# A two-block transformer kernel: rotations and two modulation blocks put between projection tiles, value tiles last, and chunk outputs regrouped by array tile

## The chip, the cores and the metric

One core of a Trainium2 chip runs the whole program. The metric is device time in microseconds (us) of one execution. TensorE is PE in the profile (its weight loads PEld), VectorE DVE, ScalarE ACT, GpSimd POOL and SyncE SP.

## The reference, cut to what matters

The input is 512 image tokens and 256 context tokens of width 1024, in float32. The first block normalises the tokens, scales and shifts them by a modulation vector (`silu(c) @ w_mod + b_mod`), projects them with one matrix `w_in` into the queries, keys and values of three mixers, and merges the mixers' outputs through gates; an expert layer follows. The three mixers are retention (`q_r`, `k_r`, `v_r` and a gate `g_r`, 4 heads of 128), attention in a window (`q_w` of 512 columns, `k_w` and `v_w` of 128) and neighbourhood attention (`q_n`, `k_n`, `v_n`). Queries and image keys of the first two are rotated by position:

```python
x1 * cos - x2 * sin, x1 * sin + x2 * cos
```

The second block has two layers. Each has, among others, gated linear attention with 4 heads (keys of 64 rows, values of 128), worked out in chunks of 128 tokens and in two directions: the output of a chunk is the scores inside it times its values, plus for each direction the queries times a state carried from the chunks before (the first chunk of a direction has none). Its modulation is `silu(c_2) @ mod_w_2[l] + mod_b_2[l]`, of 3 x 1024 columns for each layer l.

## The kernel before, in words

Every engine has its own program, written out by hand in one order, and semaphores join them. All weights come from one stream of 128 x 1024 tiles whose order is a plan (`stream_plan`, L54); SP loads two tiles at a time (1 MB) into a ring of four slots, and asks for the next pair when PE has counted the oldest one as used (`refill`, L675, is that count, hung on the first matmul of a later tile).

A projection weight is split into a high and a low part, and three matmuls are made for each product. ScalarE copies the high part (`high`, L1532) and POOL subtracts it to get the low one (`low`, L2781), each into one of two buffers, so the parts of a tile can be made when PE is through with the tile two places before. ScalarE calls `high` in its own order, ahead of a copy out of PSUM (`evac` with `ahead`, L1580). A tile that follows modulation weights in the plan (`is_modulation`, L144) is put off until `high_again` (L1544).

PSUM has eight banks. Six of them are three groups of 1024 columns, handed out in turn (`group`, L661): a group is written when the engine that reads the group three places before has let it go. The other two, 6 and 7, hold attention outputs.

`project_tile` (L721) makes 128 features of all tokens: 24 matmuls of 512 columns for image tokens, 48 of 384 for all. `project_tokens` (L737) makes values with tokens on the partitions; it takes all three groups before its first matmul. `rotations` (L820) multiplies a query or key tile by a constant matrix in full float32, one matmul of 512 columns, and VectorE's `rope` (L2079) does the rest in three steps: PSUM times sine (which frees the group), tile times cosine, and the sum. `modulation_sums` (L761) adds up 8 weight tiles into one group, 4 matmuls of 256 columns for each tile, two output rows in each of four partition strips; ScalarE copies the rows out (`modulation_rows`, L1551), and `modulation_turn` (L777) turns them into columns with eight transposes.

The order on PE around the change, in the first block:

- retention (L953 to L1015): four `q_r` tiles, four `k_r`, eight rotations, `v_r`, four `g_r`, then scores and values of each head with the modulation sums of blocks 2 to 5 between them
- window (L1009 to L1052): four `q_w` tiles (the norm of the retention outputs between the first and second), `k_w`, `v_w`, five rotations, sums and turn of block 0 of `mod_w_2[0]`, then the attention
- neighbourhood (L1054 to L1075): `v_n`, four `q_n`, four `k_n`, sums and turn of block 1, then the attention.

On POOL, `low(20)` (L2792) makes the low parts of 20 tiles, up to `v_w` counting the two before it; only then comes the end of its stage and the load of the window's sine and cosine tables.

In the second block, `ps = group("Y", l, c)` (L1381) is the output of chunk c in layer l. For each head it makes one matmul on 128 rows (values by scores) and one for each direction on 64 rows (state by queries); heads 0 and 2 have the lower 64 rows and one bank of the group, heads 1 and 3 the upper rows and the other bank. Between the scores of a chunk (`group("A", ...)`) and its output stands a projection tile that fills the time, made by `fill`. VectorE prepares the operands of the next chunk (L2588) and masks the scores (L2640 to L2645).

## Time and profile before

| | us |
|---|---|
| median of three runs | 3071.63 (3069.17 to 3072.55) |
| profiled execution, first to last instruction | 3074.3 |
| PE busy | 2851.9 (93%) |
| VectorE, ScalarE, POOL busy | 972.2, 897.8, 644.9 |
| mean granted TensorE clock | 0.955 |

The page's shares are of the span of the profiled execution. A record of a matmul lasts from its issue to its modelled end, so that matmuls overlap, and the step from one start to the next tells more than the length of one. A float32 matmul is two records, one of the split products is one. The granted clock is a share of 2.4 GHz; it is either whole or half.

### The profile page before, as it was taken

To read this page: it belongs to the slowest core of one execution; us is meant where nothing else is said; L and a number is where in the kernel's file an instruction comes from. 1 tells how busy PE (TensorE), PEld (TensorE's weight loads), DVE (VectorE), ACT (ScalarE), POOL (GpSimd) and SP (SyncE) were. 2 spreads that over 40 slices of the span, in tenths; PEclk is the share of its full clock that TensorE was granted. 3 is DMA by queue.
4 is the path that set the end of the run, shared out by engine and by line. 5 is a ranking of instruction groups with operands and counts; after the bars stand their busy time and mean duration, and the time that the engine had idled before them with its cause. 6 is when DMAs were issued, how large, how long until landed. Compare 5 with 4: busy or idle time off the path is not lost.

```text
span 3074.3 us, 37080 instructions
## 1 busy us (share of the span) xinstructions
PE 2851.9 (93%) x15238; PEld 2124.9 (69%) x15238; DVE 972.2 (32%) x1429; ACT 897.8 (29%) x1364; POOL 644.9 (21%) x323
## 2 busy tenths in 40 slices
PE   6899899999979999998999999999998989998997
PEld 3757677688754333337899667899996778566886
DVE  3322420621242112113265353311135065643113
ACT  4122333432331111104332333311134243343223
POOL 1212012044410000001221000622222231006443
PEclk8999999999989999998999899999997998999998
DMA  6143203022359999992221101111123122003222
GB/s 246 47 157 145 111 15 142 10 83 96 137 233 402 422 422 421 422 422 111 76 81 43 65 1 75 68 57 66 59 100 124 51 105 74 31 1 117 96 96 96
DMA packets 64783, 424.70 MB, mean 138 GB/s; under 512 B 6848, under 2 KB 6848, under 8 KB 18176
## 3 DMA queue, kind: packets, MB, share of 16 engines
q1 hardware_dynamic: 52416, 375.41, 31.1%
q0 software_dynamic: 3808, 27.81, 2.3%
q10 hardware_dynamic: 8416, 19.40, 1.7%
q8 instruction: 110, 1.80, 0.2%
q14 instruction: 33, 0.27, 0.0%
HBM read 405.56 MB, written 17.04 MB: 137 GB/s over the span
## 4 chain that ended last, share of the span: by engine, by line
PE 78%; DMA 8%; DVE 5%; ACT 5%; issue 2%; POOL 2%; ACTq 0%; DVEq 0%; SPq 0%; POOLq 0%
PE psum L670 75%; DMA ring<-in_weights 5%; PE psum L673 3%; DMA late_slots<-in_weights 2%; ACT hidden_high L1578 1%; ACT arena L1587 1%; DMA residual<-in_acts 1%; POOL weight_parts L2787 1%; DVE small L2114 1%; ACT hidden L1572 0%; POOL arena L2880 0%; ACT arena L1609 0%; DVE arena L2548 0%; ACT weight_parts L1542 0%; DVE merged_low L2176 0%
## 5 line engine op out<-in xcount | busy, mean ns | idle before, releaser
L670 PE MATMUL psum<-hidden_high,weight_parts 128*128 128x384 f32 (+2 forms) x3296 | 879.4, 368 | 50.9 <-DVE hidden_low L2065 18.9
L2787 POOL TENSOR_TENSOR weight_parts<-ring,weight_parts 128x1024 fp32r<-128x1024 f32 x218 | 537.8, 2469 | 1379.9 <-ACT weight_parts L1542 1363.2
L670 PEld LDWEIGHTS psum<-hidden_high,weight_parts 128*128 128x128 f32 x3296 | 615.0, 193 | 131.7 <-issue 35.7
L670 PE MATMUL psum<-hidden_low,weight_parts 128*128 128x384 f32 (+2 forms) x2160 | 659.2, 365 | 4.8 <-DVE merged_low L2176 4.8
L1542 ACT ACTIVATE weight_parts<-ring 128x1024 fp32r<-128x1024 f32 x218 | 230.3, 1059 | 1106.4 <-PE psum L670 1092.3
L670 PE MATMUL psum<-arena 128*64 128x128 f32 (+8 forms) x3120 | 524.5, 369 | 16.0 <-DMA arena<-in_weights 6.5
L670 PEld LDWEIGHTS psum<-hidden_low,weight_parts 128*128 128x128 f32 x2160 | 407.0, 192 | 44.9 <-DVE merged_low L2176 6.2
L670 PEld LDWEIGHTS psum<-arena 128*64 128x64 f32 (+3 forms) x3120 | 297.3, 162 | 182.9 <-issue 136.4
L1587 ACT ACTIVATE arena<-psum 128x512 f32<-128x512 f32 (+4 forms) x225 | 159.6, 720 | 397.7 <-PE psum L670 381.4
L2194 DVE TENSOR_TENSOR arena<-arena,psum 128x512 f32<-128x512 f32 (+1 forms) x72 | 55.9, 777 | 519.5 <-PE psum L670 518.7
L670 PE MATMUL psum<-ring,arena 128*64 128x512 f32 (+1 forms) x792 | 193.4, 600 | 15.0 <-DMA ring<-in_weights 13.2
L670 PE MATMUL psum<-arena_parts,weight_parts 128*128 128x512 f32 (+1 forms) x960 | 206.1, 372 | 0.0
L670 PEld LDWEIGHTS psum<-arena_parts,weight_parts 128*128 128x128 f32 x960 | 175.0, 188 | 26.0
L673 PE MATMUL psum<-consts_sb,arena 128*128 128x128 f32 (+2 forms) x964 | 135.0, 271 | 30.0 <-ACT arena L1609 14.4
L673 PEld LDWEIGHTS psum<-consts_sb,arena 128*128 128x128 f32 (+2 forms) x964 | 110.3, 145 | 66.6 <-ACT arena L1609 30.4
L1609 ACT ACTIVATE arena<-psum,small 128x768 f32<-128x768 f32 (+3 forms) x144 | 110.2, 765 | 153.5 <-DVE small L2114 153.5
L2114 DVE TENSOR_REDUCE small<-psum 128x1 f32<-128x768 f32 (+3 forms) x144 | 114.3, 794 | 127.1 <-PE psum L670 125.6
L670 PEld LDWEIGHTS psum<-ring,arena 128*64 128x64 f32 (+1 forms) x792 | 61.2, 138 | 126.1 <-issue 77.6
L670 PE MATMUL psum<-weight_parts,hidden_high 128*128 128x512 f32 (+1 forms) x480 | 137.9, 372 | 9.5 <-issue 7.4
L670 PE MATMUL psum<-arena,ring 128*128 128x384 f32 (+5 forms) x344 | 126.4, 532 | 4.3 <-issue 2.0
L2844 POOL DMA_DIRECT2D saved_residual<-residual x2 | 1.5, 728 | 507.6 <-DVE small L2478 504.4
L670 PEld LDWEIGHTS psum<-weight_parts,hidden_high 128*128 128x128 f32 x480 | 88.4, 192 | 27.5 <-issue 11.9
(285 smaller groups left out, 2393.6 us busy)
## 6 DMA issues: line engine op xcount, KB each, us to landing
ring<-in_weights SPq DMA_DIRECT2D x260, 1024.0 KB, 6.9
late_slots<-in_weights SPq DMA_DIRECT2D x48, 1024.0 KB, 15.3
arena<-in_weights SPq DMA_DIRECT2D x48, 1024.0 KB, 17.4
spilled_projections<-arena ACTq DMA_DIRECT2D x14, 384.0 KB, 2.3
arena<-spilled_projections ACTq DMA_DIRECT2D x3, 1536.0 KB, 12.5
residual<-in_acts POOLq DMA_DIRECT2D x1, 3072.0 KB, 19.1
arena<-in_bias POOLq DMA_DIRECT2D x1, 3072.0 KB, 10.3
arena<-in_t_count POOLq DMA_DIRECT2D x2, 1536.0 KB, 9.3
```

The source lines that it names most:

```text
L670: return nc.tensor.matmul(o, lhsT, rhs, start=start, stop=stop)
L673: return nc.tensor.transpose(o, a, C("ident")[0:a.shape[0], 0:a.shape[0]])
L1542: act_(parts[:, i % 2, 0, :], tile_at(n), ACT.Copy).then_inc(*E.sig("high_written"))
L1578: act_(Hhi[:, k, :], H3[:, k, :], ACT.Copy).then_inc(*E.sig("hidden_high"))
L1587: act_(dst, src, func, **kw).then_inc(*E.read(*name))
L1609: act_(pP[:, i % 2, 0:L + CTX], ps[:, 512 - L:768], ACT.Exp, bias=negmax[:, col:col + 1], accum_out=sums[:, col:col + 1]).then_inc(*E.read ...
L2114: ins = V.reduce_max(nm, ps[:, 512 - L:768], AXX, negate=True)
L2194: tt_(to, tok_view(mSG[:, gate_slot(f, b, g), :], chunks), bank_view(ps, chunks), ALU.mult).then_inc(*E.read("branch", key, b, g))
L2787: G_.tensor_tensor(parts[:, i % 2, 1, :], tile_at(t), parts[:, i % 2, 0, :], ALU.subtract).then_inc(*E.sig("tile_split"))
L2844: pool.dma_start(scratch[:, :, kept], R3[:, :, kept]).then_inc(sem("residual_saved"), 16)
```

## The change

In the first block, a rotation goes behind a later tile instead of behind all of them, and `g_r` goes ahead of `v_r`. The sums of the two modulation blocks are cut into steps of two or four weight tiles, placed between projection tiles, and kept in bank 6 instead of a group; the plan of the weights follows that order. These weights no longer count as modulation for `high`, so no tile is put off for them. `v_w` comes last of its stage, behind the rotations and the turn; the turn of block 1 stands between the last two `k_n` tiles. On POOL the tables are loaded two low parts earlier. In the second block the chunk output makes its four 128-row matmuls first and then the 64-row ones, lower and upper rows in turn.

```diff
@@ -32,6 +32,7 @@
 WHOLE_BRANCH = (0, 2)
+AMONG_TILES = ((("mod2", 0), 0), (("mod2", 0), 1))
 ALL = ((0, 384), (384, 384))
@@ -70,15 +71,16 @@
     out += cols("w_in", (0,), "q_r", B1["q_r"], 4) + cols("w_in", (0,), "k_r", B1["k_r"], 4)
-    out += rhs("w_in", (0,), "v_r", B1["v_r"], 512) + cols("w_in", (0,), "g_r", B1["g_r"], 4)
+    out += cols("w_in", (0,), "g_r", B1["g_r"], 4) + rhs("w_in", (0,), "v_r", B1["v_r"], 512)
     for b in range(2, 6):
         out += mod1(b)
-    out += [(("q_w", t), "w_in", (0,), None, B1["q_w"] + window_q_cols(t)) for t in range(4)]
+    q_w = [(("q_w", t), "w_in", (0,), None, B1["q_w"] + window_q_cols(t)) for t in range(4)]
+    out += q_w[0:2] + mod2(0, 0)[0:4] + q_w[2:4] + mod2(0, 0)[4:8]
     out += cols("w_in", (0,), "k_w", B1["k_w"], 1) + cols("w_in", (0,), "v_w", B1["v_w"], 1)
-    out += mod2(0, 0)
     out += rhs("w_in", (0,), "v_n", B1["v_n"], 512)
-    out += cols("w_in", (0,), "q_n", B1["q_n"], 4) + cols("w_in", (0,), "k_n", B1["k_n"], 4)
-    out += mod2(0, 1)
+    q_n, k_n = cols("w_in", (0,), "q_n", B1["q_n"], 4), cols("w_in", (0,), "k_n", B1["k_n"], 4)
+    out += q_n[0:2] + mod2(0, 1)[0:2] + q_n[2:4] + mod2(0, 1)[2:4]
+    out += k_n[0:2] + mod2(0, 1)[4:8] + k_n[2:4]
     win_rows = np.concatenate([window_q_cols(t) for t in range(4)])
@@ -144,6 +146,8 @@
     kind = name[0] if isinstance(name[0], tuple) else (name[0],)
+    if kind in AMONG_TILES:
+        return False
     return kind[0] == "mod1" or kind[0] in (("mod2", 0), ("mod2", 1))
@@ -774,9 +778,25 @@
+            def modulation_step(name, b, c, ks):
+
+                for k in ks:
+                    w = weights((name, b), k)
+                    for g in range(4):
+                        ins = mm(psum[32 * g:32 * g + 2, 6 * 512:6 * 512 + 256], c[:, k, :],
+                                 w[:, g * 256:(g + 1) * 256], k == 0, k == KT - 1)
+                        if g == 0:
+                            refill(ins)
+                    done()
+                if ks[-1] == KT - 1:
+                    ins.then_inc(sem("rows_summed"), 1)
+
             def modulation_turn(name, b, free=True):
...
-                pe.wait_ge(*E.taken(name, "row", b))
+                if (name, b) in AMONG_TILES:
+                    pe.wait_ge(*E.next("rows_taken"))
+                else:
+                    pe.wait_ge(*E.taken(name, "row", b))
                 ps = group(name, "column", b)
@@ -954,17 +974,22 @@
                 project_tile(("q_r", t), ("q_r", t), IMG, first=t == 0)
+            def turned(kind, rot, src, t):
+                pe.wait_ge(*E.taken(kind, t))
+                rotations((kind,), rot, src, (t,))
+
             for t in range(4):
                 project_tile(("k_r", t), ("k_r", t), ALL)
-            for t in range(4):
-                pe.wait_ge(*E.taken("q_r", t))
-            rotations(("q_r",), C("rot_r"), lambda t: rQ[:, t, :], range(4))
-            for t in range(4):
-                pe.wait_ge(*E.taken("k_r", t))
-            rotations(("k_r",), C("rot_r"), lambda t: rK[:, t, CTX:TOK], range(4))
-            project_tokens([("v_r", i) for i in range(4)], ("v_r",))
+                if t:
+                    turned("q_r", C("rot_r"), lambda t: rQ[:, t, :], t - 1)
             for t in range(4):
                 project_tile(("g_r", t), ("g_r", t), IMG)
+                if t == 0:
+                    turned("q_r", C("rot_r"), lambda t: rQ[:, t, :], 3)
+                else:
+                    turned("k_r", C("rot_r"), lambda t: rK[:, t, CTX:TOK], t - 1)
+            turned("k_r", C("rot_r"), lambda t: rK[:, t, CTX:TOK], 3)
+            project_tokens([("v_r", i) for i in range(4)], ("v_r",))
             pe.wait_ge(*E.next("rotated", 8))
@@ -1010,9 +1035,20 @@
                 spread(("ret", h), h * TT, range(4))
-            for t in range(1, 4):
-                project_tile(("q_w", t), ("q_w", t), IMG)
+            project_tile(("q_w", 1), ("q_w", 1), IMG)
+            pe.wait_ge(*E.next("cond2_ready"))
+            modulation_step(("mod2", 0), 0, cond2, range(0, 4))
+            project_tile(("q_w", 2), ("q_w", 2), IMG)
+            turned("q_w", C("rot_w"), lambda t: wQ[:, t, :], 0)
+            project_tile(("q_w", 3), ("q_w", 3), IMG)
+            turned("q_w", C("rot_w"), lambda t: wQ[:, t, :], 1)
+            modulation_step(("mod2", 0), 0, cond2, range(4, 8))
             project_tile(("k_w", 0), ("k_w",), ALL)
+            for t in (2, 3):
+                turned("q_w", C("rot_w"), lambda t: wQ[:, t, :], t)
+            pe.wait_ge(*E.taken("k_w"))
+            rotations(("k_w",), C("rot_w"), lambda t: wK[:, CTX:TOK], range(1))
+            modulation_turn(("mod2", 0), 0)
             hi, lo = weight_parts("v_w", 0)
@@ -1020,21 +1056,15 @@
                                  k == 0 and n == 0, k == KT - 1 and n == 2)
+                        if t == 0 and k == 0 and n == 0:
+                            refill(ins)
             ins.then_inc(psum_full, 1)
...
             done()
-            for t in range(4):
-                pe.wait_ge(*E.taken("q_w", t))
-            rotations(("q_w",), C("rot_w"), lambda t: wQ[:, t, :], range(4))
-            pe.wait_ge(*E.taken("k_w"))
-            rotations(("k_w",), C("rot_w"), lambda t: wK[:, CTX:TOK], range(1))
-            pe.wait_ge(*E.next("cond2_ready"))
-            modulation_sums(("mod2", 0), 0, cond2)
             pe.wait_ge(*E.next("rotated", 5))
...
             pe.wait_ge(*E.taken("v_w"))
-            modulation_turn(("mod2", 0), 0)
@@ -1054,9 +1084,17 @@
                 project_tile(("q_n", t), ("q_n", t), IMG)
+                if t == 0:
+                    for n in range(4):
+                        pe.wait_ge(*E.taken("R", "win", n))
+                if t % 2:
+                    modulation_step(("mod2", 0), 1, cond2, range(t - 1, t + 1))
             for t in range(4):
                 project_tile(("k_n", t), ("k_n", t), IMG_CHUNKS)
-            modulation_sums(("mod2", 0), 1, cond2)
+                if t == 1:
+                    modulation_step(("mod2", 0), 1, cond2, range(4, 8))
+                if t == 2:
+                    modulation_turn(("mod2", 0), 1)
             for t in range(4):
@@ -1064,7 +1102,6 @@
             pe.wait_ge(*E.next("queries_padded"))
-            modulation_turn(("mod2", 0), 1)
@@ -1379,16 +1416,17 @@
                     ps = group("Y", l, c)
+                    head_at = lambda h: slice((h % 2) * 512 + (h // 2) * P, (h % 2) * 512 + (h // 2) * P + P)
+                    scans = [d for d in range(2) if c != SCAN[d][0]]
                     for h in range(4):
-                        hp = 64 * (h % 2)
-                        terms = [(gV[:, c, h * P:(h + 1) * P], gAT[:, h * P:(h + 1) * P])]
-                        for d in range(2):
-                            if c != SCAN[d][0]:
-                                terms.append((gS[hp:hp + 64, d, c, h // 2, :],
-                                              QI[hp:hp + 64, 2 * d + h // 2, :]))
-                        for n, (a, b) in enumerate(terms):
-                            at = (h % 2) * 512 + (h // 2) * P
-                            ins = mm(ps[:, at:at + P], a, b, n == 0, n == len(terms) - 1)
+                        mm(ps[:, head_at(h)], gV[:, c, h * P:(h + 1) * P], gAT[:, h * P:(h + 1) * P],
+                           h < 2, False)
+                    for t in range(2):
+                        for d in scans:
+                            for b in range(2):
+                                rows = slice(64 * b, 64 * b + 64)
+                                ins = mm(ps[:, head_at(2 * t + b)], gS[rows, d, c, t, :], QI[rows, 2 * d + t, :],
+                                         False, t == 1 and d == scans[-1])
                     ins.then_inc(psum_full, 1)
@@ -1550,6 +1588,13 @@
+                if (name, b) in AMONG_TILES:
+                    act.wait_ge(*E.next("rows_summed"))
+                    for g in range(4):
+                        ins = act_(modRow[name, b][0:2, g * 256:(g + 1) * 256],
+                                   psum[32 * g:32 * g + 2, 6 * 512:6 * 512 + 256], ACT.Copy)
+                    ins.then_inc(*E.sig("rows_taken"))
+                    return
                 act.wait_ge(*E.written(name, "row", b))
@@ -1702,9 +1747,9 @@
                 evac(("k_r", t), tok_view(rK[:, t, :], ALL), ALL, ahead=True)
-            token_evac(("v_r",), rV)
             for t in range(4):
                 evac(("g_r", t), rSG[:, t, :], IMG, func=ACT.Silu, ahead=True)
+            token_evac(("v_r",), rV)
             for h in range(4):
@@ -1724,10 +1769,9 @@
                 evac(("q_w", t), wQ[:, t, :], IMG, scale=0.125, ahead=True)
+            modulation_rows(("mod2", 0), 0)
             evac(("k_w",), tok_view(wK, ALL), ALL, ahead=True)
             evac(("v_w",), wV.rearrange("p a n -> p (a n)"), n=TOK, ahead=True)
-            modulation_rows(("mod2", 0), 0)
-            high_again()
             act.wait_ge(*E.next("dve_stage_done"))
@@ -1756,12 +1800,12 @@
                 ps = cols("k_n", t)
+                if t == 2:
+                    modulation_rows(("mod2", 0), 1)
                 act_(nK[:, t, 0:CTX], ps[:, 0:CTX], ACT.Copy)
...
                     .then_inc(*E.read("k_n", t))
-            modulation_rows(("mod2", 0), 1)
-            high_again()
             act.wait_ge(*E.next("dve_stage_done"))
@@ -2789,12 +2833,13 @@
             pool.dma_start(rTab, dram["t_ret"]).then_inc(sem("ret_tables_loaded"), 16)
-            low(20)
+            low(18)
...
             pool.dma_start(area(WIN + 3584, 1024), dram["t_win"]).then_inc(sem("win_tables_loaded"), 16)
+            low(2)
             pool.wait_ge(*E.own())
```

## Rows read from the trace of the kernel before

**Rows 1.** The chain that ended last, whole span, shares by engine.

```profile
PE 78%; DMA 8%; DVE 5%; ACT 5%; issue 2%; POOL 2%; ACTq 0%; DVEq 0%; SPq 0%; POOLq 0%
```

**Rows 2.** Busy time by stretch: us from the span's start, length, engines, clock.

```profile
core 0: us, PE busy (x) PEld busy (x) DVE busy (x) ACT busy (x) POOL busy (x), PEclk, DMA share, GB/s
113.60:132.30 18.70, 9.27 (x17) 2.63 (x17) 16.63 (x23) 1.76 (x2) 2.35 (x1) 0.83 0.00 0
132.30:167.00 34.70, 34.65 (x144) 28.23 (x144) 7.99 (x8) 3.18 (x3) 7.19 (x3) 0.95 0.17 61
169.20:192.70 23.50, 23.50 (x97) 19.22 (x98) 0.00 (x0) 6.76 (x8) 6.17 (x3) 0.93 0.27 90
192.70:198.90 6.20, 5.33 (x16) 2.10 (x17) 2.66 (x5) 4.52 (x4) 0.00 (x0) 1.00 0.00 0
278.40:303.10 24.70, 24.70 (x120) 21.85 (x121) 3.29 (x6) 4.64 (x6) 8.48 (x6) 1.00 0.31 107
303.10:319.60 16.50, 16.50 (x147) 16.31 (x146) 0.00 (x0) 1.05 (x2) 0.00 (x0) 1.00 0.00 1
319.60:335.00 15.40, 9.09 (x85) 4.08 (x83) 11.16 (x17) 2.21 (x6) 0.00 (x0) 0.97 0.49 180
467.30:524.70 57.40, 57.40 (x288) 48.49 (x288) 0.00 (x0) 21.63 (x25) 15.80 (x7) 0.97 0.32 110
524.70:534.60 9.90, 4.82 (x76) 2.66 (x75) 0.00 (x0) 3.63 (x8) 0.00 (x0) 0.87 0.82 319
```

**Rows 3.** Timeline, first rotations: start us, us, engine, line, operation [idle before].

```profile
113.59 1.88 PE L670 MATMUL psum<-arena,consts_sb 128*128 128x512 f32 x4
...
114.70 0.69 DVE L2085 TENSOR_TENSOR arena<-psum,arena 128x512 f32<-128x512 f32 x1 [52.65 <-PE psum L670]
...
114.98 2.35 POOL L2787 TENSOR_TENSOR weight_parts<-ring,weight_parts 128x1024 fp32r<-128x1024 f32 x1 [5.92 <-ACT weight_parts L1542]
...
115.31 2.57 DVE L2086 TENSOR_TENSOR arena<-arena 128x512 f32<-128x512 f32 x1
...
119.55 0.67 PE L670 MATMUL psum<-arena,consts_sb 128*128 128x512 f32 x1 [1.91 <-DVE arena L2085]
```

**Rows 4.** Timeline, end of the value projection and first gate tile.

```profile
167.07 1.06 ACT L1542 ACTIVATE weight_parts<-ring 128x1024 fp32r<-128x1024 f32 x1 [7.10 <-PE psum L670]
...
168.04 2.83 ACT L1587 ACTIVATE arena<-psum 128x1024 f32<-128x1024 f32 x3
...
169.19 0.47 PE L670 MATMUL psum<-hidden_high,weight_parts 128*128 128x512 f32 x1 [2.21 <-ACT arena L1587]
```

**Rows 5.** Timeline, PE, window stage's modulation sums.

```profile
331.16 1.05 PE L670 MATMUL psum<-ring,small 128*2 128x256 f32 x16 [2.45 <-DMA ring<-in_weights]
```

**Rows 6.** Timeline, ScalarE, end of the neighbourhood projections.

```profile
525.86 0.35 ACT L1761 ACTIVATE arena<-psum 128x64 f32<-128x64 f32 x1
...
531.85 1.53 ACT L1556 ACTIVATE arena<-psum 2x256 f32<-2x256 f32 x4 [5.64 <-PE psum L670]
```

**Rows 7.** Timeline, attention outputs (545) and chunk stages: PE, one VectorE row.

```profile
545.24 0.66 PE L670 MATMUL psum<-arena 128*64 128x128 f32 x8
...
1593.46 3.68 PE L670 MATMUL psum<-arena 128*128 128x64 f32 x32
...
2553.35 7.09 PE L670 MATMUL psum<-arena 128*128 128x64 f32 x32 [1.80 <-DVE arena L2602]
...
2575.05 1.42 DVE L2640 TENSOR_TENSOR arena<-psum,consts_sb 128x256 f32<-128x256 f32 x4 [0.76 <-PE psum L670]
...
2580.33 7.91 PE L670 MATMUL psum<-arena 128*128 128x128 f32 x56
...
2614.53 2.39 PE L670 MATMUL psum<-consts_sb,small 128*128 128x128 f32 x20
```

**Rows 8.** Timeline, PE, retention: modulation sums, then scores and values.

```profile
217.69 3.63 PE L670 MATMUL psum<-ring,small 128*2 128x256 f32 x64
...
221.26 10.57 PE L670 MATMUL psum<-arena 128*128 128x512 f32 x24
```

## The prediction

> **What bounds the kernel now.** I read first the chain that ended last: PE is 78% of it and waits on other engines are a few per cent each [rows 1]. So the question for every edit is which idle stretch of PE, or which slow stretch of its clock, it takes out. Second, a table of busy times by stretch, for the stretches that the change touches [rows 2]; its two columns to compare are the length and PE's busy time. In the first stretch, the eight rotations before the values, PE is busy 9.27 of 18.7 us at a mean granted clock of 0.83 of 2.4 GHz. In the one from 319.6 (five rotations, the modulation sums, the turn) it is busy 9.09 of 15.4, and in the one from 524.7 (sums and turn again) 4.82 of 9.9. The projection stretches between them are full. Third, the timeline of all engines where the rotations start [rows 3], which shows why they are slow: a rotation takes PE two records 0.43 us apart, 0.86 us, and then VectorE 2.1 us of rope (three steps of 0.69), and with three PSUM groups no rotation can start before the rope three places back has read its group. Last, the timelines of the hand-overs [rows 4, 5, 6] and of the chunk stage [rows 7].
>
> **Retention stage.** From the first rotation (113.6) to the first modulation sum (198.9) the kernel now takes 18.7 + 34.7 + 2.2 + 23.5 + 6.2 = 85.3 us [rows 2, 4], where the 2.2 is the gap before the gate tiles. The matmuls stay; the order becomes: rotations after tiles, gate tiles, then values. Worked from the rows:
> - Six of the eight rotations stand between two tiles with 5.4 us or more of matmuls before the next one. Each costs PE 0.86 us: 5.2. VectorE has those 5.4 us for a rope of 2.1, or 4.2 when POOL is in its way (below), so nothing waits.
> - Gate tiles: 23.5 us at a clock of 0.93 [rows 2] is 3.3 us at half rate; at full rate 21.8.
> - The last two rotations stand together, and the value projection behind them takes all three PSUM groups before its first matmul, two of which are those of the rotations. That is the situation of rows 3: first rotation at 113.59, PE let go at 119.55 when the second rope has read its group. So 5.96 from the end of the last tile to the values, of which 1.72 are the two rotations.
> - Why 5.96 and not 3.9: in rows 3 the rope's second step, with both inputs in SBUF, takes 2.57 us instead of 0.69. It begins at 115.31, while POOL makes a tile's low part from 114.98 to 117.33, and ends 0.55 after it. In the new order POOL has such a tile in the same place, since ScalarE copies the next tile's high part at the end of each projection tile. I take 5.96; the other end, ropes not held up, is 3.9. The Trainium skill, SBUF — State Buffer, "Who interferes with whom", states that a VectorE instruction with two SBUF inputs and a GpSimd one reading SBUF exclude each other, and the first to start has the port; the row agrees, and by that rule it speaks against this change, which puts ropes beside POOL's tiles.
> - The value projection: 34.7 with its slow start after a 4.4 us gap, as now [rows 2]. At its end ScalarE has no high part to make first (the next tiles are put off behind the modulation), so the third group's copy, 2.83 / 3 = 0.94 us [rows 4], ends about 1.3 us after it, and nothing stands before the scores: 1.3. The ends are 1.0 and 2.2, today's gap with a high part in it [rows 4].
> - Scores until the first sum: 5.3, 6.2 less the 0.87 us wait in it, as ScalarE's exponentials start one copy after the values as they now start one copy after the gates.
>
> Sum: 5.2 + 21.8 + 6.0 + 34.7 + 1.3 + 5.3 = 74.3, so **11.0 us less**; 13 if the ropes are not held up, 15 without the slow start, 8 if the short gap before the scores costs a slow stretch too.
>
> **Window stage.** From the second query tile (278.4) to the first score (335.0): 56.6 us. PE's work in it is 24.7 + 16.5 + 9.1 = 50.3 [rows 2]. What goes: the rope waits, the DMA wait of 2.45 in the sums (four 1 MB units then have to come in 3.6 us of matmuls [rows 5]; spread between 5.4 us tiles they have time), and the wait for the sums' rows. SP's order changes with the plan, but each unit is still asked for three units ahead. On POOL the table load moves ahead of two low parts; it waits for the end of VectorE's stage, which comes during the second query tile, and queued behind it are only the low parts of k_w and v_w, needed a tile later. On ScalarE the copy of the rows now stands before that of the key tile; the sums it waits for end before that tile begins. The first ropes wait for the tables, but the group they hold is asked for again only by the key tile. What is late next: the last two query rotations follow the key tile together, with POOL's low part of the first v_n tile beside them. By rows 3 the v_w product, which needs the second one's group, starts 5.96 after the key tile; PE fills 3.5 of it (three rotations, the turn), so 2.5 idle. At the end of v_w ScalarE now makes a high part (1.0) before it copies v_w (0.8), which the scores need: 2.05 with the hand-over, like the 2.21 in rows 4; until now the sums covered it. A slow start of v_w: 1.0, between 0 and 1.7. Mode changes of three more short sums 0.4 each at most are inside these. Sum 55.8: **1 us less**, between 4.5 less and 2 more.
>
> **Neighbourhood stage.** From the first query tile (467.3) to the first score (534.6) it is 57.4 + 9.9 = 67.3 [rows 2]. After: 57.4 of tiles, 3.6 of sums (64 records, as in rows 8) and 0.4 of changes, 0.9 of turn. The turn stands behind the third key tile, and there ScalarE first makes a high part (1.0, it waits for that tile's end), then copies the rows (1.53 [rows 6]): 2.85 with the hand-over, in which PE has nothing else. After a gap of about that length (2.2 us [rows 4]) half rate came for 3.3 us: 1.7. Then the fourth key tile's copies (1.5, to 526.2 [rows 6]), now behind a high part and with no sums over them: 2.6 before the scores. Sum 69.5: **2 us more**, between 1 less and 4 more.
>
> **Chunk outputs.** Per chunk four matmuls on 128 rows and up to eight on 64, two records each. Output and scores of the next chunk are 56 records in 7.91 us; the scores alone, 32 records, 3.68 [rows 7]: 4.23 for the 24. Records of one shape in one mode stand 0.111 apart (20 in 2.39, the last one's 0.28 off), which makes 2.66; the other 1.57 is eight changes between 128 and 64 rows, 0.196 each. The new order has two, and its 64-row matmuls alternate between upper and lower rows and between two banks. What such pairs do is in no row. One end: they run one after the other, 16 x 0.111. The other: together, 8 x 0.111, as the pairs on 64 columns do, 8 records in 0.66 us, 0.056 apart [rows 7]. I take the second, the nearest row. A chunk is then 0.89 + 0.39 + 0.89 = 2.17, 2.06 less; the two first ones with one scan 1.61 less. By the Trainium skill, TensorEngine Tiling (Array Packing), "Key Properties", a change of mode drains the array and different tiles run in parallel; the trace agrees with the drain (0.196 us), and the second half would give this same sum.
> PE is without gaps in the first layer: 4 x 2.06 + 2 x 1.61 = 11.5. In the second VectorE is nearly as late: the scores of its second chunk wait 1.80 for it, and its masks for the third begin only 0.76 after it was free [rows 7]. The first chunk's gain is lost there and 1 us of the next two; the last keeps its own: 5.2. **16.7 less**; 10.5 if pairs don't run together.
>
> **Sum.** -11.0 - 1 + 2 - 16.7 = -26.7. The stages behind each are started by the one before, and the weight ring is refilled as PE frees it, so an earlier end moves all that follows. The profiled span is 3074.3, 2.7 above the median of the runs shown, 3071.6; taken from the median: **3045 us**.
>
> **The rivals.**
> - Row pairs one by one, or VectorE bounds the first layer's chunks too: -20 to -14, 3051 to 3058. For it: second layer [rows 7]. Against: six chunks of the first have no gap. 0.20.
> - Ropes not held by POOL and no slow starts: -13 to -15, -3 and 0, with -16.7 for chunks: 3037. Rows 3 are against it. 0.10.
> - Slower: the insertions bring down the clock. Their place is the fifteen spots between tiles where a rotation, sums of 1 to 2 us or a turn now stand. Price: one stretch at half rate, 3.3 us as in the gate tiles [rows 2], costs 1.7; one at each spot is 25, all of the gain; two at each is 50, 3095. It decides from 53 us of half rate on. For it: the clock did fall after 2.2 us gaps. Against: retention scores after 3.63 us of small sums keep full rate, 24 records in 10.57, 0.44 apart [rows 8]. 0.03. The Trainium skill, TensorE: Matmul & The Clock Gate, "A second HAM failure mode", tells of such falls where PE idles briefly between PSUM groups; rows 8 show none.
> - Nothing measurable: the new hand-overs (rows 4 and 6 in new places) eat 11 and the chunks give 8 or less: 3066 to 3072. 0.05.
>
> **How the numbers follow.** Forecast 0.62, its own range 3038 to 3051. The range 3031 to 3058 takes in the first two rivals and the bounds. A measurement of this kernel can tell some 0.2%, 6 us. Faster: 0.62 + 0.20 + 0.10 and 0.01 of the last case: 0.93; within: 0.04; slower: 0.03.
>
> **What would show it.** Right: rotations 0.86 us long between tiles with no idle before or after; some 4.2 us idle before the values and 1.3 before the scores; 2.5 and 2.05 around v_w; about 2.9 before the turn behind the third key tile; chunk outputs of 24 records in 2.2 us, pairs with the same start. Wrong: half rate between the tiles, or outputs of over 3 us.

## The result and the profile after

The changed kernel takes 3064.95 us (median of ten executions, 3058.22 to 3071.90), the kernel before 3073.16 (ten, 3069.17 to 3081.80). The ratio is 0.9969, with a 95% interval from 0.9958 to 0.9981: about 9.5 us less, between 6 and 13. The forecast was 26.7 less and 3045; its range ended at 3058.

The profiled execution spans 3058.5 us, 15.8 less than that of before. It is one of the quicker ones (3060.31 for a median of 3064.95), and the one of before is above its median, so that 15.8 overstates the difference. From the page after, the shares of the chain that ended last:

```profile
PE 78%; DMA 8%; DVE 5%; ACT 5%; issue 2%; POOL 2%; ACTq 0%; SPq 0%; DVEq 0%; POOLq 0%
```

The shares are those of [rows 1] to the percent. Where the time went shows when both traces are laid beside each other: both have 15,238 matmul records in the same stages, and the lead of the changed kernel over the one before, at records of the same number, is

| up to | lead, us | change in the stage | forecast |
|---|---|---|---|
| record 400, ahead of the rotations | -1.7 | | |
| first retention scores and sums | 11.4 | 13.0 gained | 11.0 gained |
| window attention | 1.7 | **9.7 lost** | 1 gained |
| neighbourhood attention | -2.6 | 4.3 lost | 2 lost |
| end of the router and the experts | -0.5 | 2.1 gained (nothing edited) | |
| end of the first layer's chunks | 15.7 | 16.2 gained | 11.5 gained |
| start of the second layer's chunks | 17.8 | 2.1 gained (nothing edited) | |
| their end | 15.8 | **2.0 lost** | 5.2 gained |
| last matmul | 15.9 | | |

Retention and the first layer did what was forecast or more. The window stage lost nearly all that retention won, and the second layer won nothing. First the first block, as busy times by stretch (the columns as in [rows 2]):

```profile
core 0: us, PE busy (x) PEld busy (x) DVE busy (x) ACT busy (x) POOL busy (x), PEclk, DMA share, GB/s
112.00:141.80 29.80, 29.80 (x131) 23.98 (x130) 16.23 (x13) 7.80 (x9) 9.61 (x4) 1.00 0.20 71
141.80:147.80 6.00, 1.88 (x5) 0.58 (x4) 4.80 (x5) 1.54 (x2) 2.34 (x1) 1.00 0.00 0
147.80:182.50 34.70, 34.50 (x144) 28.10 (x144) 7.98 (x8) 4.32 (x5) 4.79 (x2) 0.95 0.18 61
...
297.50:303.50 6.00, 3.63 (x16) 1.51 (x14) 4.73 (x5) 1.87 (x2) 2.35 (x1) 1.00 0.02 7
303.50:332.60 29.10, 29.01 (x144) 28.85 (x144) 4.65 (x8) 0.00 (x0) 0.00 (x0) 0.54 0.00 1
...
518.70:522.20 3.50, 0.88 (x8) 0.88 (x8) 0.00 (x0) 3.35 (x7) 2.28 (x1) 0.80 0.00 0
522.20:533.30 11.10, 11.09 (x50) 9.33 (x49) 0.17 (x1) 0.50 (x2) 0.06 (x1) 0.76 0.01 1
```

The rotations now stand in a stretch in which PE is busy all 29.8 us, at a clock of 1.00. The two that are left before the values cost 6.0 us with 1.88 of work in them; the values take 34.7, as before [rows 2]. Then the window stage: 303.5 to 332.6 is v_w alone, 144 products without a gap, at a mean clock of 0.54: the first 2 us of it are at full rate, the rest at half. Before, v_w and three records around it took 16.5 at 1.00 [rows 2]. The last two rows are the turn in the neighbourhood stage and the fourth key tile behind it, at a clock of 0.76. The timeline of the same execution has the hand-overs (start, length, engine, line, operation, in brackets the idle time before and who ended it):

```profile
143.47 2.62 DVE L2130 TENSOR_TENSOR arena<-arena 128x512 f32<-128x512 f32 x1
...
147.82 0.47 PE L674 MATMUL psum<-weight_parts,hidden_high 128*128 128x512 f32 x1 [4.14 <-issue]
...
183.63 4.10 PE L674 MATMUL psum<-arena 128*128 128x512 f32 x9 [1.32 <-ACT arena L1632]
...
299.24 2.69 DVE L2130 TENSOR_TENSOR arena<-arena 128x512 f32<-128x512 f32 x1
...
303.59 0.30 PE L674 MATMUL psum<-weight_parts,hidden_high 128*128 128x128 f32 x1 [2.05 <-DVE arena L2129]
...
334.71 1.19 PE L674 MATMUL psum<-arena 128*128 128x256 f32 x2 [2.11 <-ACT arena L1632]
...
518.79 1.06 ACT L1580 ACTIVATE weight_parts<-ring 128x1024 fp32r<-128x1024 f32 x1 [7.99 <-PE psum L674]
519.75 1.52 ACT L1594 ACTIVATE arena<-psum 2x256 f32<-2x256 f32 x4
...
521.33 1.01 PE L677 MATMUL psum<-consts_sb,arena 2*128 2x2 f32 x8 [2.63 <-ACT arena L1594]
...
536.49 2.50 PE L674 MATMUL psum<-arena 128*128 128x128 f32 x12 [3.20 <-ACT arena L1807]
```

The rope's second step takes 2.62 at 143.47 and 2.69 at 299.24, as in [rows 3]. The idle times are 4.14 before the values, 1.32 before the retention scores, 2.05 before v_w, 2.11 before the window scores, 2.63 before the turn and 3.20 before the neighbourhood scores. At 518.79 ScalarE makes a high part before it copies the rows (519.75), and the turn waits for both.

The second layer's chunks, in the same view:

```profile
2530.93 2.52 POOL L2831 TENSOR_TENSOR weight_parts<-ring,weight_parts 128x1024 fp32r<-128x1024 f32 x1 [6.54 <-ACT weight_parts L1580]
2531.17 3.00 DVE L2641 TENSOR_TENSOR arena<-arena 64x256 f32<-64x256 f32 x2
...
2535.46 7.09 PE L674 MATMUL psum<-arena 128*128 128x64 f32 x32 [3.80 <-DVE arena L2646]
...
2549.09 5.86 PE L674 MATMUL psum<-arena 128*128 128x128 f32 x56
...
2561.75 2.35 POOL L2831 TENSOR_TENSOR weight_parts<-ring,weight_parts 128x1024 fp32r<-128x1024 f32 x1 [8.01 <-ACT weight_parts L1580]
2561.78 2.59 DVE L2638 TENSOR_TENSOR arena<-arena 128x256 f32<-128x256 f32 x1
...
2566.43 7.09 PE L674 MATMUL psum<-arena 128*128 128x64 f32 x32 [3.96 <-DVE arena L2646]
```

An output with the scores of the next chunk, 56 records, takes 5.86 us at 2549.09; before it took 7.91 [rows 7]. That is the 2.05 that was forecast (2.06). But at 2535.46 the scores wait 3.80 us for VectorE where they waited 1.80 before [rows 7], and at 2566.43 another 3.96, where before 56 records ran through. Ahead of both a step of VectorE that takes 0.84 (two of 0.42) or 0.42 us elsewhere takes 3.00 and 2.59; POOL began a tile's low part 0.24 and 0.03 us earlier. The 32 score records behind each wait take 7.09 instead of 3.68 [rows 7]: half rate again. The first of the two holds is no work of the change. The kernel before has it too, and the same half rate behind its wait of 1.80 [rows 7]:

```profile
2548.77 2.57 POOL L2787 TENSOR_TENSOR weight_parts<-ring,weight_parts 128x1024 fp32r<-128x1024 f32 x1 [6.50 <-ACT weight_parts L1542]
...
2549.05 3.00 DVE L2597 TENSOR_TENSOR arena<-arena 64x256 f32<-64x256 f32 x2
```

So at the first wait the time that PE won comes back as 2.0 us more of waiting; the second hold, with its wait and its half rate, is new.

### The profile page after: what moved, and what is told of

It reads as the page before. It is cut to its first block, busy times and chain, and to the rows that moved or that the text cites. A ratio compares the mean times of both kernels' runs of the same rounds, so it can differ in the third digit from the quotient of the medians.

```text
span 3058.5 us, 37095 instructions
## 1 busy us (share of the span) xinstructions
PE 2835.6 (93%) x15238; PEld 2118.3 (69%) x15238; DVE 993.8 (32%) x1431; ACT 898.5 (29%) x1364; POOL 645.9 (21%) x323
## 4 chain that ended last, share of the span: by engine, by line
PE 78%; DMA 8%; DVE 5%; ACT 5%; issue 2%; POOL 2%; ACTq 0%; SPq 0%; DVEq 0%; POOLq 0%
PE psum L674 75%; DMA ring<-in_weights 5%; PE psum L677 3%; DMA late_slots<-in_weights 2%; ACT hidden_high L1623 1%; POOL weight_parts L2831 1%; DMA residual<-in_acts 1%; ACT arena L1632 1%; DVE small L2158 1%; ACT hidden L1617 0%; POOL arena L2925 0%; ACT weight_parts L1580 0%; ACT arena L1654 0%; DVE arena L2592 0%; DVE merged_low L2220 0%
## 5 line engine op out<-in xcount | busy, mean ns | idle before, releaser
L674 PE MATMUL psum<-arena 128*64 128x128 f32 (+8 forms) x3120 | 502.6, 367 | 28.4 <-DVE arena L2646 7.8
L674 PEld LDWEIGHTS psum<-arena 128*64 128x64 f32 (+3 forms) x3120 | 283.5, 161 | 188.1 <-issue 142.5
L674 PE MATMUL psum<-weight_parts,hidden_high 128*128 128x512 f32 (+1 forms) x480 | 148.9, 394 | 11.3 <-issue 7.2
L674 PEld LDWEIGHTS psum<-weight_parts,hidden_high 128*128 128x128 f32 x480 | 97.7, 215 | 28.2 <-issue 13.0
```

The lines of the kernel that those rows point to most:

```text
L674: return nc.tensor.matmul(o, lhsT, rhs, start=start, stop=stop)
```

## The experiments

| run | median, us (executions) | ratio to before | 95% interval |
|---|---|---|---|
| changed kernel | 3064.95 (10) | 0.9969 | 0.9958 to 0.9981 |
| outputs alone | 3061.10 (12) | 0.9958 | 0.9944 to 0.9971 |
| halves apart | 3067.92 (10) | 0.9982 | 0.9967 to 0.9997 |
| first layer only | 3066.19 (12) | 0.9971 | 0.9959 to 0.9983 |
| low parts later | 3061.68 (6) | 0.9964 | 0.9949 to 0.9978 |
| v_w sooner | 3054.28 (6) | 0.9933 | 0.9914 to 0.9952 |
| gap filled | 3051.66 (4) | 0.9925 | 0.9909 to 0.9942 |
| wide matmuls inside v_w | 3060.88 (10) | 0.9959 | 0.9947 to 0.9971 |
| rows sooner | 3060.30 (9) | 0.9948 | 0.9932 to 0.9965 |
| retention and outputs | 3049.68 (5) | 0.9926 | 0.9913 to 0.9939 |
| together | 3032.70 (4) | 0.9863 | 0.9845 to 0.9882 |

An interval is some 4 to 6 us to either side, so a difference of 5 us between two rows is at the edge of what these times tell; the profiles tell more.

**The window stage: v_w sooner.** In the changed kernel:

```diff
             project_tile(("k_w", 0), ("k_w",), ALL)
-            for t in (2, 3):
-                turned("q_w", C("rot_w"), lambda t: wQ[:, t, :], t)
-            pe.wait_ge(*E.taken("k_w"))
-            rotations(("k_w",), C("rot_w"), lambda t: wK[:, CTX:TOK], range(1))
-            modulation_turn(("mod2", 0), 0)
+            turned("q_w", C("rot_w"), lambda t: wQ[:, t, :], 2)
             hi, lo = weight_parts("v_w", 0)
...
             done()
+            turned("q_w", C("rot_w"), lambda t: wQ[:, t, :], 3)
+            pe.wait_ge(*E.taken("k_w"))
+            rotations(("k_w",), C("rot_w"), lambda t: wK[:, CTX:TOK], range(1))
+            modulation_turn(("mod2", 0), 0)
```

> The changed kernel with v_w right behind the key tile and one rotation, and the other two rotations and the turn behind v_w. Theory (the gap of 2.05 us ahead of v_w costs the clock, and v_w then stays at half rate to its end): v_w takes 16.5 us instead of 29.0; behind it two ropes, the copy of the keys and perhaps a low part of POOL in their way, 6 to 8 us until the first score instead of 2.1. From the end of the key tile to the first score 23.5 to 25.5 us instead of 37.1: 11.5 to 13.5 less than the changed kernel, about 21 to 23 less than the one before. Rival (products of 128 columns run at half rate in this place whatever stands before them): v_w 29 us, the stage 36 to 38, no gain over the changed kernel.

Its profile, v_w with the end of the rotation before it, and then the stretch to the first score:

```profile
core 0: us, PE busy (x) PEld busy (x) DVE busy (x) ACT busy (x) POOL busy (x), PEclk, DMA share, GB/s
296.70:312.80 16.10, 16.10 (x146) 16.10 (x145) 4.02 (x3) 1.12 (x2) 2.37 (x1) 1.00 0.01 2
312.80:321.30 8.50, 2.33 (x12) 0.98 (x12) 7.16 (x9) 1.75 (x2) 3.50 (x4) 0.77 0.67 222
```

144 products in 16 us at a clock of 1.00, though PE then waits 5.96 us for ropes before the scores. The first score comes 25.6 us after the end of the key tile (295.69 to 321.32), in the changed kernel 37.1 (297.57 to 334.71). The theory holds, its number too: 11.5 us, and 11 in the times.

**Gap filled.** That run moved v_w as well as the idle. So here the order stays and only the idle goes, into work that nobody needs:

```diff
             modulation_turn(("mod2", 0), 0)
+            for i in range(10):
+                mm(psum[:, 7 * 512:8 * 512], Hhi[:, i % KT, 0:P], Hhi[:, i % KT, CTX:TOK], True, True)
             hi, lo = weight_parts("v_w", 0)
```

> The changed kernel with ten more matmuls of 512 columns between the turn and v_w, into a bank that nobody reads: 2.2 us of work for PE in place of the 2.05 us of idle. Theory (the idle ahead of v_w is what brings the half rate): v_w takes 16.5 us instead of 29.0, the first score comes about 12 us earlier, as in the run with v_w sooner. Rival (v_w in this place runs at half rate because of what it is, 128-column products with a weight load each, or because of the turn before it): v_w still 29 us, no gain.

Timeline, PE, from the ten matmuls to v_w's first record and to the first score:

```profile
302.06 2.56 PE L674 MATMUL psum<-hidden_high 128*128 128x512 f32 x10
304.46 0.22 PE L674 MATMUL psum<-weight_parts,hidden_high 128*128 128x128 f32 x1
...
322.79 0.67 PE L674 MATMUL psum<-arena 128*128 128x256 f32 x2 [2.14 <-ACT arena L1634]
```

No idle is left before v_w at 304.46, its 144 products take 16 us (last start 320.38), and the first score comes at 322.79, 12 us sooner than in the changed kernel. More work made the kernel 13 us quicker than the changed one. In the profiles of six runs with the idle of 2.05 before v_w (the changed kernel, halves apart, first layer only, low parts later, rows sooner, and the next one) v_w starts or falls to half rate; from its first product to its last it takes 28.6 us in the changed kernel and 30.2 to 30.5 in the four others that leave it alone. In the six without it (the kernel before, v_w sooner, this one, outputs alone, retention and outputs, together) it takes 15.9 to 16.3.

**Wide matmuls inside v_w.** Here the idle stays, and sixteen matmuls of 512 columns stand after the first 48 of v_w's products:

```diff
+                if t == 1:
+                    for i in range(16):
+                        mm(psum[:, 7 * 512:8 * 512], Hhi[:, i % KT, 0:P], Hhi[:, i % KT, CTX:TOK], True, True)
```

> The changed kernel with sixteen matmuls of 512 columns, into a bank that nobody reads, after the first 48 of the 144 products of v_w; the idle before v_w stays. Theory (once the clock is down, the 128-column products of v_w keep it there, and wider ones bring it back): half rate until the wide ones, full rate in the 96 products behind them, 10.7 us for these instead of 20.4: with the wide ones at 3.5 to 6.9 us, v_w ends 3 to 6 us earlier than in the changed kernel. Rival (the clock stays down for a time whatever runs, or until the next idle): the 96 products take 20.4 us, v_w ends 6 to 7 us later.

By stretch: v_w before the wide ones, around them, and the 96 products behind them.

```profile
core 0: us, PE busy (x) PEld busy (x) DVE busy (x) ACT busy (x) POOL busy (x), PEclk, DMA share, GB/s
...
306.00:311.00 5.00, 5.00 (x25) 5.00 (x25) 0.82 (x2) 0.00 (x0) 0.00 (x0) 0.50 0.00 0
311.00:316.00 5.00, 5.00 (x20) 4.23 (x20) 0.00 (x0) 0.00 (x0) 0.00 (x0) 0.66 0.02 3
316.00:327.00 11.00, 11.00 (x96) 10.84 (x95) 0.00 (x0) 0.00 (x0) 0.00 (x0) 1.00 0.00 0
```

PE is busy throughout all three rows. The clock is 0.50 before, rises during the wide matmuls and is 1.00 behind them, where the 96 products take 10.7 us. v_w with the wide ones in it takes 25.6 us, 3 to 5 less than without them. So it is not the time since the idle that brings the rate back: in the changed kernel v_w's products run for 26.7 us at half rate without a gap.

**Rows sooner.** The neighbourhood stage of the changed kernel, with two lines of ScalarE's order exchanged:

```diff
+                if t == 2:
+                    modulation_rows(("mod2", 0), 1)
                 high()
                 act.wait_ge(*E.written("k_n", t))
                 ps = cols("k_n", t)
-                if t == 2:
-                    modulation_rows(("mod2", 0), 1)
```

> The changed kernel, where ScalarE copies the modulation rows of block 1 ahead of the high part that it makes at the end of the third key tile. Theory (the 2.63 us before the turn are ScalarE's high part and copies, and the half rate behind them comes from that gap): no gap before the turn, the fourth key tile at full rate, 5.5 to 6 less than the changed kernel. Rival 1 (the half rate comes anyway): 2.6 less. Rival 2 (the wait goes to the scores, which have to wait for other copies): 0. v_w is as in the changed kernel: if its half rate belongs to the order and is no accident of one execution, it takes about 29 us here too.

Timeline of PE, the turn and the first neighbourhood score:

```profile
520.99 0.65 PE L677 MATMUL psum<-consts_sb,arena 2*128 2x2 f32 x8
...
533.39 3.64 PE L674 MATMUL psum<-arena 128*128 128x128 f32 x12 [3.23 <-ACT arena L1807]
```

The turn has no idle before it, and the fourth key tile behind it takes 8.6 us instead of 11.0. From the first product of v_n to the first neighbourhood score this run takes 100.8 us, the kernel before 102.4 and the changed kernel 106.3: 5.5 better, as the theory said. But the changed kernel's profile is the slowest of seven that have its order there. They take 103.4 to 106.3, each with the same idle of 2.63 before the turn, and the half rate comes behind it in four of them only: the fourth key tile, from its first product to its last, takes 9.8 to 11.0 us in the changed kernel, halves apart, first layer only and gap filled, and 8.2 to 8.3 in v_w sooner, low parts later and wide matmuls. The turn of v_w sooner, and PE's stretch behind it (columns as in [rows 2]):

```profile
509.48 0.65 PE L677 MATMUL psum<-consts_sb,arena 2*128 2x2 f32 x8 [2.63 <-ACT arena L1594]
...
510.20:518.90 8.70, 8.46 (x48) 7.19 (x48) 0.17 (x1) 0.85 (x3) 0.22 (x1) 1.00 0.01 2
```

So the idle itself is ScalarE's order, as the theory has it; whether half rate follows differs from profile to profile, and against the three without it this run is 2.7 to 2.9 better, which is the idle alone. The 3.23 before the scores stay. In the times it is 6.5 less than the changed kernel, at the edge of what the two intervals tell.

**Outputs alone.** The kernel before with the last hunk of the change and nothing else.

> The kernel before with nothing but the regrouped chunk outputs. Theory (a chunk with both scans is 2.05 us shorter, and only the first layer keeps it, as VectorE ends last in the second): 4 x 2.05 + 2 x 1.6 = 11.4 us less in the first layer, between 3 more and 1 less in the second, so 8 to 12 us less in all. Rival 1 (both layers keep it): 16 to 19 less. Rival 2 (the saving of the whole change comes from the retention stage and the clock, and the outputs give under 5 us): 0 to 5 less.

12.9 us less (9 to 17): this part alone gives as much as the whole change. In its profile the first layer's outputs save 1.60 and 2.05 us each, as forecast; there it gains 16 on the profile of before, since that execution has a stretch of 10 us at half rate in its third chunk (48 records in 9.94 us, 7.01 in the chunk before it), which costs it 4.8, and this one has none. In the second layer it gains 5.2 to the last chunk output, not the 0 of the theory. Two meetings of POOL and VectorE around the second layer's first scores show why; this run, and the changed kernel below it:

```profile
2513.46 0.69 DVE L2577 TENSOR_TENSOR arena<-arena 128x512 f32<-128x512 f32 x1
...
2513.58 2.83 POOL L2788 TENSOR_TENSOR weight_parts<-ring,weight_parts 128x1024 fp32r<-128x1024 f32 x1 [21.42 <-ACT weight_parts L1543]
...
2514.07 4.56 DVE L2582 TENSOR_TENSOR arena<-arena 128x1024 f32<-128x1024 f32 x2
...
2519.00 1.22 DVE L2587 TENSOR_SCALAR arena<-arena 128x2048 f32<-128x2048 f32 x1
2519.02 3.46 POOL L2788 TENSOR_TENSOR weight_parts<-ring,weight_parts 128x1024 fp32r<-128x1024 f32 x1 [2.61 <-ACT weight_parts L1543]
```

```profile
2516.43 2.47 POOL L2831 TENSOR_TENSOR weight_parts<-ring,weight_parts 128x1024 fp32r<-128x1024 f32 x1 [20.10 <-ACT weight_parts L1580]
...
2516.68 2.77 DVE L2620 TENSOR_TENSOR arena<-arena 128x512 f32<-128x512 f32 x1
...
2521.87 2.52 POOL L2831 TENSOR_TENSOR weight_parts<-ring,weight_parts 128x1024 fp32r<-128x1024 f32 x1 [2.97 <-ACT weight_parts L1580]
...
2522.09 3.38 DVE L2630 TENSOR_SCALAR arena<-arena 128x2048 f32<-128x2048 f32 x1
```

At the first meeting VectorE begins 0.12 us before POOL here and keeps its 0.69, but the step behind it is held instead (4.56 for two that take 2.34 in the changed kernel), so nothing is won yet. At the second it is 0.02 us ahead and keeps its 1.22; in the changed kernel it is 0.22 behind, and the same step takes 3.38. That is one hold less, 2.16 us, on VectorE's path. VectorE is ahead at the first meeting, and keeps its 1.22 at the second, in the profiles of this run, of halves apart and of retention and outputs, which have one wait in the second layer's chunks and gain 4.1 to 5.2 there. It is behind in the other nine, and the kernel before is one of them, so part of the 5.2 comes of a hold that before has, and not of the shorter outputs. Of the nine, the changed kernel, v_w sooner, rows sooner, gap filled and wide matmuls have two waits, and lose 2.0 to 2.2.

**First layer only.** The changed kernel with the old order of the matmuls `if l == 1`.

> The changed kernel with the chunk outputs of the second layer as before, those of the first regrouped. Theory (in the second layer VectorE and POOL's place beside it set the end, so that the shorter outputs only come back as waits): within 3 us of the changed kernel, 5 to 12 less than before. Rival (the prediction's term: the second layer keeps 5.2 us): 5 more than the changed kernel, 2 to 5 less than before.

0.9971 against 0.9969, and in its profile the second layer's chunks lose 0.2 us on before, without the shorter outputs (56 records take 7.91 there), where the changed kernel loses 2.0 with them. The theory's side, though the intervals would not exclude a few us.

**Low parts later.** POOL's program for the second layer:

```diff
-                low(24)
+                low(24 if l == 0 else 21)
+                for c in range(3 if l else 0):
+                    pool.wait_ge(*E.upto("chunk_operands", TT + 2 + c))
+                    low()
```

> The changed kernel, where in the second layer POOL makes three low parts only after VectorE's operands of the next chunk. Theory (the waits of 3.80 and 3.96 us before the scores are VectorE steps that a low part of POOL held up by 2.15 us, and the half rate behind them comes from those waits): the steps in question take 0.4 us instead of 2.6, the waits shrink to 1.6 us or vanish, the scores run at full rate: between 4 and 10 us less than the changed kernel. Rival (VectorE's own work, some 12 us per chunk, bounds the layer whatever POOL does): the held steps move to other places, waits as long as now, no gain.

Timeline of the first wait, of the low part that now comes after it with the step that it holds up, of the next step held in this way, and of the last wait:

```profile
2543.07 5.80 PE L674 MATMUL psum<-arena 128*128 128x64 f32 x32 [1.65 <-DVE arena L2646]
2543.09 2.85 POOL L2831 TENSOR_TENSOR weight_parts<-ring,weight_parts 128x1024 fp32r<-128x1024 f32 x1 [8.95 <-DVE arena L2646]
2543.66 4.51 DVE L2625 TENSOR_TENSOR arena<-arena 128x1024 f32<-128x1024 f32 x2
...
2558.18 4.50 DVE L2625 TENSOR_TENSOR arena<-arena 128x1024 f32<-128x1024 f32 x2
...
2572.13 7.09 PE L674 MATMUL psum<-arena 128*128 128x64 f32 x32 [3.21 <-DVE arena L2646]
```

Both sides were partly right. The first wait shrinks from 3.80 to 1.65, and the held step (4.51 for 2.35) now lies where nobody waits at once. But the last wait is still 3.21. The step at 2558.18 is held as well, by 2.15 us, and from it to that wait VectorE pauses once, for 0.84 us; so most of the wait is a held step that moved, as the rival said, and the rest, some 1.1 by this estimate, VectorE's own work. The profile gains 1.6 on before to the last chunk output, where the changed kernel loses 2.0; by the ratios the run is 1.5 us less than the changed kernel, within the intervals.

**Halves apart.** The changed kernel with the loop over b outermost in the outputs:

```diff
-                    for t in range(2):
-                        for d in scans:
-                            for b in range(2):
+                    for b in range(2):
+                        for t in range(2):
+                            for d in scans:
```

> The changed kernel, where a chunk output makes all its matmuls on the lower 64 rows and then all on the upper ones, in place of lower and upper in turn. Theory (neighbours on different halves of the rows run together): the 24 records of a chunk take 0.89 + 0.39 + 1.78 = 3.06 us instead of 2.15, and the first layer is 4 x 0.89 + 2 x 0.44 = 4.4 us longer; the second layer, where VectorE ends last, about the same. Rival (only the changes between 128 and 64 rows cost, and halves run one after the other in any order): 2.15 as now, no difference.

Timeline, one middle chunk of the first layer with the next scores:

```profile
1651.11 6.41 PE L674 MATMUL psum<-arena 128*128 128x128 f32 x56
```

6.41 for 5.86: 0.55 us more, not 0.89, and nothing more in the chunks with one scan. The records say how: in the changed kernel a 64-row record of the lower and one of the upper half start 6 to 7 ns apart, and pairs follow each other at 0.112; here the first four lower ones of a chunk with two scans run alone, and then three pairs start 4 to 6 ns apart although the lower ones were all issued first; with one scan all four pairs do, 13 to 14 ns apart. So halves do run together, and part of the pairs form without the alternation. With that the theory's mechanism holds, its number does not.

**Retention and outputs.** The kernel before with these two parts of the change, and the window and neighbourhood stages as they were.

> The kernel before with the new order of the retention stage and the regrouped chunk outputs, the window and neighbourhood stages as they were. Theory (these two parts are the gain, the other two a loss): 12 us for the retention stage and 13 for the outputs, 23 to 25 less than the kernel before, 13 to 16 less than the changed one. Rival (an earlier end of the retention stage is lost again in the old window stage, in its wait for weights): 13 to 16 less than before.

22.7 us less (19 to 27), and its profile is 12.3 ahead at the end of the retention stage and 11.2 in the window attention. The two parts add up, and the earlier end is not lost in the old window stage. So the other two parts of the change cost some 13 us.

**Together.** The changed kernel with v_w sooner, the rows sooner, the low parts later, the copies of the last key tile ahead of a high part, and two more edits: each rotation of the retention stage two tiles earlier (`q_r` 0 behind `q_r` 3, and so on), so that none is left before the values, and

```diff
-                ps = [group(*name, p) for p in range(TT // 2)]
+                ps = {}
...
+                            if t // 2 not in ps:
+                                ps[t // 2] = group(*name, t // 2)
```

> The changed kernel with v_w sooner, the rows sooner, the last key tile's copies ahead of a high part, the low parts of the second layer later, each rotation of the retention stage two tiles earlier, and a value projection that takes each PSUM group only where it first writes it. By the runs so far: 12 us less for v_w, 6 for the rows, 1 for the copies, 4 to 8 for the low parts, 4 to 6 for the gap before the retention values: 27 to 33 less than the changed kernel, 3032 to 3038 us. Rival (parts of it meet again in a later wait, above all in the first layers behind them): under 20 less, over 3045.

3032.70, ratio 0.9863 (0.9845 to 0.9882): 42 us less than before and 32 less than the changed kernel, as summed. By stretch, the gate tiles and then the value projection of the retention stage:

```profile
core 0: us, PE busy (x) PEld busy (x) DVE busy (x) ACT busy (x) POOL busy (x), PEclk, DMA share, GB/s
125.00:146.00 21.00, 21.00 (x90) 16.62 (x89) 15.91 (x13) 7.00 (x9) 8.62 (x4) 1.00 0.17 61
146.00:182.00 36.00, 34.69 (x144) 26.71 (x143) 7.12 (x7) 9.12 (x8) 6.48 (x3) 1.00 0.15 53
```

PE is busy all 21 us up to the values and, with the 1.3 before the scores, in the stretch after; the clock stays at 1.00.

## Why the prediction was wrong

**The step that failed** is in the window stage: "A slow start of v_w: 1.0, between 0 and 1.7." The idle before v_w was forecast well (2.5; it is 0.42 and 2.05 around the turn), and so was the one behind it (2.05; it is 2.11). But half rate behind an idle was priced from the gate tiles, 3.3 us of it [rows 2, 4]. Those are matmuls of 512 columns, and v_w's are of 128. v_w stayed at half rate to its end, 29.1 us for 16.5, which is 12.6 in place of 1.0. No row of before has 128-column products after an idle, but one has narrow ones: behind 1.80 us of idle 32 score records of 64 columns took 7.09 us instead of 3.68 [rows 7], half rate to their end. The honest upper bound for that term was all of v_w at half rate, 16.5 more, and the upper end of the range would then have stood some 15 us higher. The runs show the idle as the cause: without it, v_w sooner or with the gap filled, the time falls by 11 and 13.5 us, and wide matmuls inside v_w end the half rate. What they do not separate is the idle from the turn's eight 2-column matmuls, which stand ahead of it in all six profiles that have it.

**The second layer** was the next: 5.2 were to stay, and the profile loses 2.0. The prediction saw that VectorE is nearly as late, and gave up the first chunk for it. The first chunk's gain was lost as it said. It did not ask where POOL's low parts would lie once PE came earlier, though it had done so for the ropes: a step that POOL did not hold before is held in the third chunk. A held step on VectorE's path is worth 2.15 us, the wait that it makes brings half rate for the scores (3.4), and the third chunk lost more than it had won. The Trainium skill, SBUF — State Buffer, "Who interferes with whom", states that a VectorE instruction with two SBUF inputs contends with a GpSimd one that reads SBUF, and that issue order decides who blocks; the trace agrees, with 2.77 us for a step that began 0.25 behind POOL and 0.69 where it began 0.12 ahead. What puts VectorE ahead in three profiles and behind in nine, the runs do not explain; where it is ahead, in outputs alone, the layer gains 5.2, which is the forecast's number but not its working.

**The neighbourhood stage** came out about as forecast: 2 lost, and to the first score 3.9 in the changed kernel's profile, 1.0 to 2.7 in the six others with its order. The idle before the turn was 2.63 for 2.85, and the idle before the scores 3.20 for 2.6. Half rate behind the turn was priced at 1.7; it cost 2.4 in the changed kernel (11.0 for a tile of 8.6) and nothing in three profiles of the seven.

**Retention** came as forecast: 11.0, and 11.5 to 13.3 in the nine profiles that have the new order as it is (outputs alone, with the old order there, gains 2.2 on the profile of before, so that some of the excess belongs to that execution). Rotations between tiles leave no idle, the last two cost 6.0 for 5.96, the rope's step held by POOL took 2.62 for 2.57, and the gap before the scores was 1.32 for 1.3.

**First layer**: 4 x 2.05 + 2 x 1.60 = 11.4, forecast 11.5. The 4.8 beyond that in the profile is a stretch of half rate which only that execution of before has. That halves of the rows run together was a choice between two ends, and it was the right one.

**Sum.** 26.7 less 11.6 for v_w, 7 for the second layer and up to 2 for the neighbourhood stage is 6 to 8, against 9.5 measured (6 to 13). Of the rivals, the one in which VectorE bounds the chunks was partly true, in the second layer and not in the first. The slower one had the right agent, the clock, and neither the place nor the price: not fifteen spots at 1.7 each, but one at 12.6. Nearest in size was the one given 0.05, in which hand-overs eat 11 us: one of them, the idle before v_w, did, though by the clock behind it and not by its own length.

## What to carry to other kernels

Price an idle time of TensorE by what runs behind it, and not by the idle alone: ahead of narrow products bound the cost by their whole length at half rate, and put narrow products behind wide ones without a gap. When a stage is reordered, look at the hand-over into its next one: here a wait of 2 us cost 12.6, and ten wasted matmuls were cheaper than the wait. Before an earlier end is counted as a gain, ask which engine's work it slides beside, since VectorE and POOL hold each other up at the scale of a whole instruction.

## What was not expected of the hardware

At half rate v_w's 128-column products, each with a weight load, kept PE without a gap for 26.7 us, and the granted clock stayed at 0.5 (1.2 GHz) to their end; at full rate the same 144 products stay there, 16.1 us at 1.00. Sixteen matmuls of 512 columns between them brought it back to 1.00. An idle of 2.05 us before them, behind the small turn, was enough in six profiles of six; an idle of 2.63 before the other turn brought the clock down in four of seven. The Trainium skill, TensorE: Matmul & The Clock Gate, "A second HAM failure mode", tells of the clock falling where PE idles briefly between groups; the trace agrees, and what one such fall costs here ranges from 2.4 us before a tile of 256-column matmuls to 12.6 before the 128-column products of v_w.

With 64-row matmuls PE starts records of the two halves 4 to 14 ns apart even when all of one half are issued first, for three pairs of eight or four of four; alternating them in the program is worth 0.55 us in a chunk with two scans and nothing in one with a single scan.
